# Two-layer hybrid S5 and gated-linear-attention trunk: row halves alternate in the attention output, single-chunk position adds, a reordered first front

### What is the reference?

```python
h = rmsnorm(x, p['norm_g']) * (1.0 + scale) + shift
u_a, gate_a, q, k, v, gate_b, g_low, m_a, m_b = jnp.split(h @ p['w_in'], ...)
# branch A: diagonal complex scan in both directions (u_a), GELU, GLU, silu(gate_a)
# branch B: gated linear attention, 4 heads (DK 64, DV 128), both directions
    o_intra = jnp.einsum('bnhij,bnjhe->bnihe', scores, v)          # masked scores inside a chunk
    o_inter = jnp.einsum('bnihd,bnhde->bnihe', q * jnp.exp(b), s_start)
o = rmsnorm(o_f + jnp.flip(o_b, 1), gla_norm_g) * silu(gate_b)
merged = sigmoid(m_a) * (y_a @ w_pa) + sigmoid(m_b) * (y_b @ w_pb)
x = x + gate * (merged @ w_o)            # before layer 0: xs = x_sample + grid_pos_embed
```

### What does the change do?

Three parts. (1) The output stage is one loop over 16 units (c, tt, half) instead of two loops over items (h2, tt). A unit has both heads of two chunks: its scores and its products with SH are issued with h2 innermost, so that successive matmuls read partitions 0 to 63 and 64 to 127 and write different banks; scores use two banks instead of four, sums four banks instead of two, the norm of an item is asked for two units later, and the loops of c = 0 and c = 1 are joined. (2) The position embedding of layer 0's wo is added in 32 pieces of 128x512 instead of 8 of 128x2048, 12 of them at the last six merge steps and 20 within wo. (3) In the first front the norms of tiles 0 to 2 come ahead of the table piece B1, only B0 to B2 are done in the front, B3 to B7 and the Z pieces are laid anew into the u, x and gate stages; DVE writes hT for tiles 1 and 2 and half of tile 3 (all four were ACT's), and the stores of GTc and K are issued apart.

```diff
-    NBF = 4
+    NBF = 2
...
+    IN_U = [{2: [("B", 3, 0), ("B", 3, 1)], 4: [("B", 4, 0), ("B", 4, 1)], 6: [("B", 5, 0), ("B", 5, 1)], 8: [("B", 6, 0), ("B", 6, 1)], 10: [("B", 7, 0), ("B", 7, 1)], 12: [("Z", 0, 0)], 13: [("Z", 0, 1)], 15: [("Z", 1, 0)]},
...
+    IN_X = [{0: [("Z", 1, 1)], 1: [("Z", 2, 0)], 3: [("Z", 2, 1)], 5: [("Z", 3, 0)], 7: [("Z", 3, 1)], 10: [("Z", 4, 0)], 11: [("Z", 4, 1)], 14: [("Z", 5, 0)], 15: [("Z", 5, 1)]},
...
+    IN_G = [{0: [("Z", 6, 0)], 1: [("Z", 6, 1)], 4: [("Z", 7, 0)], 5: [("Z", 7, 1)]}, {}]
...
+    def dve_norm_out(tt, xt):
+        for c in range(4 if tt == NTT - 1 else 0, 8):
+            dve.wait_ge(s_nx, 0, tt, c // 4)
+            ins = dve.on(dve.i.tensor_scalar(hTs(c, tt * 512, 512), xt[:, c * 512:(c + 1) * 512], gs[:, c:c + 1], modv[:, c:c + 1], ALU.mult, ALU.add), s_mod, 0, "gs")
+        s_hTd.inc(ins, tt)
...
-        for c in range(8):
+        for c in range(4 if tt == NTT - 1 else 8):
...
-    FRONT = [("m", 0), ("m", 1), ("x", 0), ("D", 0), ("n", 0), ("B", 0), ("m", 2), ("x", 1), ("D", 1), ("n", 1), ("B", 1), ("m", 3), ("x", 2), ("D", 2), ("n", 2), ("B", 2),
-             ("m", 4), ("m", 5), ("m", 6), ("m", 7), ("x", 3), ("mod", 0), ("D", 3), ("sq", 3), ("h", 0), ("rt", 3), ("B", 3), ("h", 1), ("h", 2), ("B", 4), ("h", 3), ("D", 4), ("D", 5), ("D", 6), ("D", 7)]
+    FRONT = [("m", 0), ("m", 1), ("x", 0), ("D", 0), ("n", 0), ("B", 0), ("m", 2), ("x", 1), ("D", 1), ("n", 1), ("m", 3), ("x", 2), ("x", 3), ("D", 2), ("n", 2), ("B", 1),
+             ("m", 4), ("m", 5), ("m", 6), ("m", 7), ("sq", 3), ("mod", 0), ("h", 0), ("H", 1), ("H", 2), ("rt", 3), ("h", 3), ("H", 3), ("B", 2), ("D", 3), ("D", 4), ("D", 5), ("D", 6), ("D", 7)]
...
+        def scores(g):
+            c, tt, half = unit(g)
...
+                pe.wait_ge(s_pm, l, g - 1, 1)
+            for nl in range(2):
+                n = tt * 4 + half * 2 + nl
+                for d in range(2):
+                    col = (nl * 2 + d) * 128
+                    for h2 in range(2):
+                        mm = pe.i.matmul(PS[h2][:, col:col + 128], KE[c][d][h2 * 64:(h2 + 1) * 64, n * 128:(n + 1) * 128], QE[c][d][h2 * 64:(h2 + 1) * 64, n * 128:(n + 1) * 128], start=True, stop=True)
...
+        for g in range(NU):
+            if g < NU // 2:
+                pe_st(l, 1, 2 * g)
+            if g + 1 < NU:
+                scores(g + 1)
+            if g >= 2:
+                norm(g - 2)
+            if g < NU // 2:
+                pe_st(l, 1, 2 * g + 1)
+            sums(g)
+        norm(NU - 2)
+        norm(NU - 1)
...
+    POS_MERGE = {58: [0, 1], 59: [2, 3], 60: [4, 5], 61: [6, 7], 62: [8, 9], 63: [10, 11]}
+    POS_WO = {0: [12], 1: [13, 14], 2: [15], 3: [16, 17], 4: [18], 5: [19, 20], 6: [21], 7: [22, 23],
+              8: [24], 10: [25], 12: [26], 14: [27], 16: [28], 18: [29], 20: [30], 22: [31]}
...
-            if l == 0 and q in (57, 62):
-                dve_pos_wo({57: 0, 62: 1}[q])
+            if l == 0 and q in POS_MERGE:
+                for n in POS_MERGE[q]:
+                    dve_pos_wo(n)
```

More of the change, by code:

```diff
@@ L374, in build @@
     s_hT = stream("hT_done")
+    s_hTd = stream("hT_dve")
     s_tv = stream("tab_v")
@@ L441, in build @@
     s_xos = [stream("xo_st%d" % i, 16) for i in range(NTT)]
-    IN_U = [{0: [("B", 5, 0), ("B", 5, 1)], 5: [("B", 6, 0), ("B", 6, 1)], 8: [("B", 7, 0), ("B", 7, 1)], 11: [("Z", 0, 0)], 12: [("Z", 0, 1)], 14: [("Z", 1, 0)], 15: [("Z", 1, 1)]},
+    IN_U = [{2: [("B", 3, 0), ("B", 3, 1)], 4: [("B", 4, 0), ("B", 4, 1)], 6: [("B", 5, 0), ("B", 5, 1)], 8: [("B", 6, 0), ("B", 6, 1)], 10: [("B", 7, 0), ("B", 7, 1)], 12: [("Z", 0, 0)], 13: [("Z", 0, 1)], 15: [("Z", 1, 0)]},
             {4: [("Z", 2, 0)], 5: [("Z", 2, 1)], 8: [("Z", 3, 0)], 9: [("Z", 3, 1)], 12: [("Z", 4, 0)], 13: [("Z", 4, 1)], 15: [("Z", 5, 0)]}]
-    IN_X = [{0: [("Z", 2, 0)], 1: [("Z", 2, 1)], 6: [("Z", 3, 0)], 7: [("Z", 3, 1)], 12: [("Z", 4, 0)], 13: [("Z", 4, 1)]},
+    IN_X = [{0: [("Z", 1, 1)], 1: [("Z", 2, 0)], 3: [("Z", 2, 1)], 5: [("Z", 3, 0)], 7: [("Z", 3, 1)], 10: [("Z", 4, 0)], 11: [("Z", 4, 1)], 14: [("Z", 5, 0)], 15: [("Z", 5, 1)]},
             {0: [("Z", 5, 1)], 3: [("Z", 6, 0)], 4: [("Z", 6, 1)], 10: [("Z", 7, 0)], 11: [("Z", 7, 1)]}]
-    IN_G = [{1: [("Z", 5, 0)], 2: [("Z", 5, 1)], 5: [("Z", 6, 0)], 6: [("Z", 6, 1)], 9: [("Z", 7, 0)], 10: [("Z", 7, 1)]}, {}]
+    IN_G = [{0: [("Z", 6, 0)], 1: [("Z", 6, 1)], 4: [("Z", 7, 0)], 5: [("Z", 7, 1)]}, {}]
     blocks = []
@@ L643, in sp_z, with sp_gt_out, sp_k_out @@
     def sp_z(l, b):
+        sp_gt_out(l, b)
+        sp_k_out(l, b)
+    def sp_gt_out(l, b):
         jq, d = b // 2, b % 2
-        gtc, kb = g_tiles(l, b)
+        gtc = g_tiles(l, b)[0]
         sp.wait_ge(s_tv, l, "GTc", b)
         s_tgo[d].inc(sp.i.dma_start(out=TB_GT[l][d].ap()[:, jq * 2048:(jq + 1) * 2048], in_=gtc[:]), l, b)
+    def sp_k_out(l, b):
+        jq, d = b // 2, b % 2
+        kb = g_tiles(l, b)[1]
         sp.wait_ge(s_ta, l, "K", b, 1)
@@ L666, in sp_bt_in @@
         if l == 0:
-            sp.wait_ge(s_hT, 0, 2)
+            sp.wait_ge(s_hTd, 2)
         else:
@@ L1186, in pe_u @@
             pe.wait_ge(s_nrt, 0, NTT - 1)
+            pe.wait_ge(s_hTd, NTT - 1)
         wv = [pe_w("u", l, wb) for wb in range(2)]
@@ L1219, in s5_space @@
             eng.wait_ge(s_hT, 0, NTT - 1)
+            eng.wait_ge(s_hTd, NTT - 1)
     def act_u(l):
@@ L1710, in act_st @@
                 s_gp.inc(act.i.activation(SX[si][:], Tc[:], AF.Copy, scale=EBL[c][d][:, pv:pv + 1]), l, c, kp, d)
[L1714 to L1730, removed]
+    NU = 4 * NTT
@@ new lines, in unit, with item, sum_bank, unit_sums @@
+    def unit(g):
+        c, u = divmod(g, 2 * NTT)
+        return c, u // 2, u % 2
+    def item(m):
+        c, tt, h2 = unit(m)
+        return c, h2, tt
+    def sum_bank(m):
+        return 2 + (m // 2 % 2) * 2 + m % 2
+    def unit_sums(g):
+        c, tt, half = unit(g)
+        return (c, 1, tt) if half else (c, "u", tt)
+    def pe_out(l):
+        def scores(g):
+            c, tt, half = unit(g)
+            if g == 0:
+                pe.wait_ge(s_lgv, l, 1, 1, NTT - 2, "KE")
+            else:
+                pe.wait_ge(s_pm, l, g - 1, 1)
[5 more added lines that the diff above has]
+                        mm = pe.i.matmul(PS[h2][:, col:col + 128], KE[c][d][h2 * 64:(h2 + 1) * 64, n * 128:(n + 1) * 128], QE[c][d][h2 * 64:(h2 + 1) * 64, n * 128:(n + 1) * 128], start=True, stop=True)
+            s_scm.inc(mm, l, g)
+        def norm(m):
+            pe.wait_ge(s_oa, l, *item(m), "sq")
+            if m == 0:
+                pe.wait_ge(s_qe, l, 1, "v", NT - 1)
+            else:
+                pe.wait_ge(s_oa, l, *item(m - 1), "ln")
+            s_onm.inc(pe.i.matmul(PS[6][:], onesH[:], OSQ[m % 2][:], start=True, stop=True), l, *item(m))
+        def sums(g):
+            c, tt, half = unit(g)
+            if g % (2 * NTT) == 0:
+                for d in range(2):
+                    pe.wait_ge(s_sa, l, c, NT - 1, d)
+            if g == 0:
+                pe.wait_ge(s_lgv, l, 1, 1, NTT - 1, "KE")
+            elif g == 2:
+                pe.wait_ge(s_lga, l, 1, 1, NTT - 1, "sp")
+                pe.wait_ge(s_kte, l, 1, NTT - 1)
+            elif half == 0:
+                pe.wait_ge(s_ow, l, g - 3)
+            for nl in range(2):
+                n = tt * 4 + half * 2 + nl
+                col = (half * 2 + nl) * 128
+                for d in range(2):
+                    for h2 in range(2):
+                        pe.i.matmul(PS[sum_bank(c * 2 * NTT + tt * 2 + h2)][:, col:col + 128], SH[c][d][h2 * 64:(h2 + 1) * 64, n * 128:(n + 1) * 128], QE[c][d][h2 * 64:(h2 + 1) * 64, n * 128:(n + 1) * 128],
+                                    start=((half, nl, d) == (0, 0, 0)), stop=False)
+            for h2 in range(2):
+                pe.wait_ge(s_pm, l, g, h2)
@@ L1777, in pe_out @@
-        for d in range(2):
-            pe.wait_ge(s_sa, l, c, NT - 1, d)
-        scores(0)
[L1780 to L1809, removed]
-                step(tab)
[L1811 to L1819, removed]
@@ L1821, in dve_out @@
-    def dve_out(l, c, tab=None):
-        v = dve.i
[L1823 to L1834, removed]
+                        pc = (nl * 2 + d) * 128
@@ new lines, in sums @@
+                        mm = pe.i.matmul(PS[sum_bank(c * 2 * NTT + tt * 2 + h2)][:, col:col + 128], VT[c][:, n * 256 + h2 * 128: n * 256 + (h2 + 1) * 128], PM[(g % 2) * 2 + h2][:, pc:pc + 128], start=False, stop=((half, nl, d) == (1, 1, 1)))
+                if half == 1:
+                    s_om.inc(mm, l, c, h2, tt)
+            if half == 0:
+                s_om.inc(mm, l, c, "u", tt)
+        scores(0)
+        for g in range(NU):
[8 more added lines that the diff above has]
+            sums(g)
@@ new lines, in pe_out, with act_out, root, square @@
+        norm(NU - 2)
+        norm(NU - 1)
+    def act_out(l, tab):
+        def root(m):
```

(104 more changed lines are left out.)

### Where does the old version spend its time?

One profiled execution on the slowest core, in us unless ns is written; L12 is line 12 of the kernel. 1 busy time (PEld: TensorE's weight loads), 2 busy tenths in 40 slices (PEclk: granted clock), 3 DMA queues, 4 the chain that ended last, 5 costly groups with the idle time before them and its releaser, 6 DMA issues.

```text
span 1404.2 us, 21284 instructions; the slowest of 8 cores (1388.0 to 1404.2 us)
## 1 busy us (share of the span) xinstructions
PE 1127.4 (80%) x7648; PEld 626.2 (45%) x7648; DVE 938.9 (67%) x1402; ACT 666.5 (47%) x1150; POOL 120.1 (9%) x175
## 2 busy tenths in 40 slices
PE   0323999947878786899979798997898788999995
PEld 0213864424444553444424386444455454444442
DVE  5887689964436668979556774995556766245455
ACT  2348664544537664233315747355577663222242
POOL 2810000000120003000000000000000000000000
PEclk9856999978989655999989889998999756999998
DMA  8996548952792122356883864944112311368114
GB/s 172 198 139 128 145 104 124 125 74 66 87 142 43 36 59 30 70 80 101 197 170 118 167 195 91 145 51 116 25 17 37 61 43 38 45 141 181 16 65 175
DMA packets 181398, 141.09 MB, mean 100 GB/s; under 512 B 53744, under 2 KB 154672, under 8 KB 180272
## 3 DMA queue, kind: packets, MB, share of 16 engines
q1 hardware_dynamic: 94736, 98.74, 28.1%
q0 software_dynamic: 86560, 41.00, 25.6%
HBM read 136.96 MB, written 43.75 MB: 129 GB/s over the span
## 4 chain that ended last, share of the span: by engine, by line
PE 49%; DVE 25%; ACT 11%; DMA 8%; issue 6%; SPq 0%; DVEq 0%; ACTq 0%; POOL 0%; POOLq 0%
PE ps L1931 9%; PE ps L2004 7%; PE ps L1933 5%; PE ps L1194 4%; PE ps L1499 3%; DVE T L1284 3%; DMA mb<-w_mod 3%; DVE T L1286 3%; PE ps L1440 2%; PE ps L1142 2%; DMA tb_bt<-stg 2%; PE ps L1506 2%; DVE T L1285 2%; ACT hT L857 2%; DVE E L1292 1%
## 5 line engine op out<-in xcount | busy, mean ns | idle before, releaser
L1931 PE MATMUL ps<-hT,wbf 128*128 128x512 bf16 x768 | 182.7, 381 | 9.9 <-DVE tAb L1974 7.8
L1953 ACT ACTIVATE sg<-ps 128x512 f32<-128x512 f32 x96 | 57.3, 597 | 185.0 <-PE ps L1933 182.4
L2004 PE MATMUL ps<-mg,wbf 128*128 128x512 bf16 x512 | 116.4, 390 | 7.8 <-DVE mg L1975 7.8
L1931 PEld LDWEIGHTS ps<-hT,wbf 128*128 128x128 bf16 x768 | 73.7, 98 | 100.5 <-issue 17.1
L1362 PE MATMUL ps<-hT,wbf 128*128 128x512 bf16 x512 | 111.9, 379 | 0.0
L534 POOL DMA_DIRECT2D wbf<-w_in x42 | 37.0, 883 | 784.4 <-PE ps L1933 253.1
L1974 DVE TENSOR_TENSOR tAb<-sg,ps 128x512 f32<-128x512 f32 x64 | 43.9, 686 | 61.4 <-ACT sg L1953 60.5
L2004 PEld LDWEIGHTS ps<-mg,wbf 128*128 128x128 bf16 x512 | 51.0, 100 | 72.2 <-issue 14.8
L2044 DVE SCALAR_TENSOR_TENSOR xo<-ps,gate_l,xo 128x512 f32<-128x512 f32 x64 | 46.7, 747 | 46.9 <-PE ps L2004 46.5
L1194 PE MATMUL ps<-wbf,hT 128*128 128x256 bf16 x512 | 63.2, 286 | 18.0 <-ACT hT L2059 9.8
L1362 PEld LDWEIGHTS ps<-hT,wbf 128*128 128x128 bf16 x512 | 49.4, 98 | 59.9 <-issue 1.2
(11 more groups left out here) (271 smaller groups left out, 2223.6 us busy)
## 6 DMA issues: line engine op xcount, KB each, us to landing
wbf<-w_in POOLq DMA_DIRECT2D x32, 512.0 KB, 8.9
xt<-x SPq DMA_DIRECT2D x4, 2048.0 KB, 45.2
tb_bt<-stg SPq DMA_DIRECT2D x32, 256.0 KB, 3.2
Bt<-tb_bt SPq DMA_DIRECT2D x8, 1024.0 KB, 9.2
GT<-tb_gt SPq DMA_DIRECT2D x16, 512.0 KB, 7.6
mb<-w_mod POOLq DMA_DIRECT2D x16, 512.0 KB, 13.3
xo<-x SPq DMA_DIRECT2D x4, 2048.0 KB, 23.0
xs_scr<-xo SPq DMA_DIRECT2D x4, 2048.0 KB, 10.0
```

The lines of the kernel that those rows point to most:

```text
L1931: pe.i.matmul(b1[:], wm[:, kt, oc2 * 128:(oc2 + 1) * 128], hTs(kt, tt * 512, 512), start=(kt == 0), stop=(kt == 7))
L1953: s_ma.inc(act.i.activation(SG[q % 2][:], PS[(q % 2) * 2][:], AF.Sigmoid), l, part, b, oc2, tt)
L2004: mm = pe.i.matmul(PS[q % 6][:], wv[oc // 2][:, kt, (oc % 2) * 128:(oc % 2 + 1) * 128], mg[:, kt * T + tt * 512: kt * T + (tt + 1) * 512], ...
```

### How fast was the old version?

| what | value |
|---|---|
| median of 3 runs (lowest, highest) | 1405.28 us (1404.12, 1449.44) |
| profiled execution: time, span of the slowest core | 1405.25 us, 1404.2 us (cores 1388.0 to 1404.2) |
| busy share PE / DVE / ACT | 80% / 67% / 47% |
| granted PE clock, 450 to 510, 510 to 600, 1100 to 1200 us | 0.65, 0.70, 0.59 |
| DMA share, 0 to 131 us | 0.93 |
| first u projection matmul on the chain | 130.71 us |
| S5 chain of layer 0, first step on the chain | 209.56 us |
| Pm (mask) on DVE, one of 64 | 683 ns |
| ors, then yb on DVE, in the chain near 1178 us | 0.76, 0.70 us |
| position add xo<-xo,pet, one of 8 (128x2048) | 2282 ns |

### What happened to the run time?

Faster: a run takes 1.2% less time than it did.

| | before | changed |
|---|---|---|
| undisturbed runs of the first comparison | 1403.94 to 1405.28 us | 1387.54, 1388.47 us |
| ratio, 95% interval | 1 | 0.9877 [0.9855, 0.9898] |
| profiled execution: slowest core; median of the cores | 1404.2; 1396.7 us | 1386.5; 1379.7 us |
| mean granted PE clock, cores | 0.868 to 0.874 | 0.882 to 0.893 |

What follows compares the result with a forecast made beforehand. The prediction took three stages, each bound by something else, with the S5 chain setting its stage's end and DVE limiting c = 1 of the output stage. 1405 - 22 - 14 - 4 = 1365 us, range 1345 to 1386.

Steps and rivals of the forecast that it cites:

- 22 us from the front: Front of layer 0: u projection starts near 108 us, S5 chain near 180 to 190, gain arrives at stage end: -22 us.
- 14 from the output stage: Output stage, both layers together: overlapping row halves, a shorter serial loop at c = 0 and no loop joint: -14 us.
- 4 from the position adds: Layer 0's position adds: 32 pieces cost the same DVE time, but no 4.56 us block stops PE: -4 us.
- the sum for the tables: Front, DVE: five BtT tables (four instructions of about 1.23 us) and eight GTc tables remain, about 70 us.
- the forecast of 180 to 190 us: Layer 0: the S5 chain, which starts after the last GTp at 208.24 us, could start near 180 to 190.
- The rival named in the prediction: Front bound by loads and DVE, PE waits for tables, short matmuls don't overlap: 1412 us; within 2% had 0.24.
- the mechanism: Output stage: matmuls on alternating row halves overlap; eight 256-column ones take 1.03 us, four on all rows 0.97.
- the rival's last point: Output stage: short 128-column matmuls don't overlap because their weight loads are as long; part of the 1412 us case.
- 5 us in c = 1: Layer 1's output stage, c = 1: repeat falls from 3.47 us to about 2.85: -5 us.
- 8 times 0.5 us at c = 0: Output stage, c = 0: the serial loop loses half of the scores, about 0.5 us in each of 8.
- the limit named: Output stage, c = 1: PE falls toward 2.5 us, two masks and the scaling make DVE the limit at about 2.85.

### Why was the prediction wrong?

The forecast was 1365 us (1345 to 1386), with 22 us from the front, 14 from the output stage and 4 from the position adds; the measured ratio, 0.9877 [0.9855, 0.9898], is 17 us, to 1388 us. The direction was right; the front gave less than half of what was forecast and the output stage little more than half, and for the position adds the runs leave it open between nothing and some 3 of the 4 us.

**Main cause.** The new front starts the u projection 21 us sooner (129.5 to 108.3 us in the median of the cores, forecast 108), but DVE still has 13 tables of five instructions, 6.3 us each, to compute before the serial S5 chain may start, and that work sets the pace: the chain starts at 199.9 instead of 208.6 us and the y products at 292.8 instead of 300.7. The front alone, in the kernel before, gave just that (chain at 199.4, y products at 292.5 us, ratio 0.9967 [0.9938, 0.9995]). With one of the five DVE instructions of each GTc table left out of the changed kernel, 9.8 us of work, the chain started 6.0 us sooner still.

**The step that failed in the front** is the sum for the tables. The prediction put them at about 70 us, with four instructions of 1.23 us in a BtT table. There are five: 5 tables every 6.31 us and 8 every 6.38 us make 82.6 us. These 12.6 us are nearly all of what the front fell short by (22 us forecast, 8.7 us at the start of the chain). Counted from 108.3 us, DVE cannot be done before 190.9 us, even with no stop, so that the forecast of 180 to 190 us was out of reach; stops of 9.7 us on the slowest core, 8.09 us of it for a Z piece that PE reaches only behind the u transposes, bring it near the measured 199.9. Of the 8.7 us, 7.9 reach the y products. The rival named in the prediction, that the front is bound by its loads, and that DVE's work and PE's waits for tables inside the u stage eat the gain, was half true: the u projection did start 21 us sooner, but the stretch from u to x grew from 45.1 to 56.7 us.

**Output stage: the mechanism was right in layer 1, layer 0 was missed.** That matmuls on the two row halves run side by side was read from the S5 output stage of before, and holds: eight scores matmuls went from 0.96 to 0.54 us, with 107 ns from one matmul to the next of the same half in both. So the rival's last point, that short 128-column matmuls don't overlap, did not come true. Layer 1's stage fell by 7.5 us (79.4 to 71.9). The prediction's terms, 5 us in c = 1 and 8 times 0.5 us at c = 0, make 9 us a layer, though it wrote 14 for both without saying why. In c = 1 a unit went from 3.47 to 2.83 us on average, forecast 2.85; that the number fits is in part luck, as the chain runs there for the most part through the square, norm matmul, Ln and Exp of one item at a time, every 2.65 to 2.86 us, and not through DVE, the limit named. At c = 0 one item went from 5.49 to 5.07 us (scores at 1108.19 and 1113.68 us before, at 1111.11 and 1116.18 now). With the halves kept apart by matmuls on all rows this stage took 88.5 us and the kernel 1415 us. That order also makes more changes between 64 and 128 rows, about 0.4 us in each of 16 units; taken off (an estimate) that leaves about 82 us, still no less than the 79.4 before, so it is the overlap that pays and not the joined loops. **The step that failed in the output stage** is that layer 0 was counted like layer 1. There the stage stayed at 87.8 against 88.5 us, and at 88.2 with this part alone. Its second half belongs to the next layer's tables. Windows of the slowest cores, from the first scores to about the first table instruction and from there to the merge, before and changed (us from start to end, length, PE, PEld, DVE, ACT, POOL busy, granted clock, DMA share, GB/s):

```profile
466.90:522.40 55.50, 42.34 (x333) 28.84 (x330) 36.30 (x77) 33.35 (x81) 0.00 (x0) 0.51 0.16 45
522.40:555.40 33.00, 19.55 (x136) 13.01 (x137) 27.50 (x58) 17.02 (x24) 10.78 (x30) 0.50 0.03 9
```

```profile
457.70:512.30 54.60, 28.70 (x325) 18.37 (x328) 34.90 (x73) 31.07 (x78) 0.00 (x0) 0.59 0.14 40
512.30:545.60 33.30, 14.70 (x133) 8.91 (x137) 29.11 (x60) 19.46 (x29) 10.59 (x30) 0.50 0.07 19
```

PE is busy 13.6 us less in the first window and 4.9 us less in the second, and the first became 0.9 us shorter, the second 0.3 us longer. The second holds DVE's table steps (29 of 33 us busy). The first ends only when the tables' parameters are loaded, which waits for the last item of c = 0. In the changed order that item is scaled only in the second step of c = 1, and the chain of waits shows the engines standing before that load:

```profile
506.42 0.70 DVE yb L1860
507.24 0.34 SPq L631
...
509.05 3.04 DMA Dcol<-s_d
512.11 0.24 ACT ldt L1091
```

The load of ldt, one of the parameters, is issued 49.7 us after the first scores before (at 516.6 us) and 49.9 us after them now (at 507.6). This reading of layer 0 is from the two traces; no run tested it alone.

**Position adds: right where they act, in part lost behind them.** The merge of layer 0 became 5.0 us shorter (forecast 4 in all). On core 0 PE waited 5.3 us for tAb (DVE's product in the merge) and 5.5 us for the last sum before wo; it now waits 2.9 and 2.3. But the next layer's stretch from u to x became 3.9 us longer (four cores took 45.7 to 46.7 us, the others 51.0 to 52.5). With this part alone it became 6.7 us longer, and the ratio was 1.0000 [0.9967, 1.0032], though over all its undisturbed executions the cores ended 3.3 us sooner in the median; whether this part alone gains 0 or some 3 us is not settled. The chain of waits of the changed kernel shows what the stretch waits for on the slowest core:

```profile
798.00 20.43 DMA tb_gt<-GTp
```

A 512 KB store of a table, 4.4 us in the median of layer 0 before, takes 20.43 us here, and DVE needs its buffer. That it shares the queues with the stores of x and the weight loads close behind wo is the likely reason; no run took these away.

**The sum.** In the profiled executions the parts alone (front, output stage, position adds) move the end of the cores by 6.7, 7.9 and 0 us in the median, and the whole change by 17.0. The same median averaged over all undisturbed executions (9, 7 and 8 against 21 of the kernel before) moves by 7.9, 8.4 and 3.3 us, 19.6 together, and by 18.7 for the whole change (2 executions of another comparison). With executions of one kernel some 1.5 us apart, the parts add up within the noise. The forecast had 22, 14 and 4 us.

### What carries over to other kernels?

When a stage is made to start sooner, add up what each engine still has to do before the next serial step, instruction by instruction, and don't let the forecast of that step fall below this sum: here it was 108 + 83 us and that alone bounded the gain at less than what was forecast. Where a stage holds work of the next one, as the table steps here, shortening the stage's own engine can buy nothing until those steps and their loads move too; layer 0 gained 0.7 us where layer 1 gained 7.5. A few microseconds gained ahead of a stage that waits for stores in flight can be given back to those stores in part.

### What did the runs show of the hardware?

- Matmuls on rows 0 to 63 and 64 to 127 run side by side also when four of one half are issued before four of the other: with all four of one head (one half) issued before those of the other the eight records start in pairs 13 to 14 ns apart, 82 to 107 ns from pair to pair, and take as long as in alternation (0.55 and 0.54 us in the chains of waits, 1386.7 against 1388.0 us for the kernel). The records don't name the rows; that the pairs join the two halves is inferred from the kernel before, where eight on one half start 107 ns apart, and from the run in which a matmul on all rows between the halves ended the pairing. The Trainium skill, "TensorE: Matmul & The Clock Gate", section "The mechanism" of its part on packing small matmuls, says that tiles on different row groups overlap, which these runs confirm, and that matmuls keep strict program order in start and end; the pairs seen here, if they join the two halves, don't fit the second, and the measurement decides.
- A change between matmuls on 64 and on 128 rows costs PE about one more 128-column matmul at a granted clock of 0.50: four take 0.54 us and eight 0.96 us from the start of the group to that of the next, 107 ns a matmul and as much again. Where a group on all rows follows another on all rows no such cost shows, though this was seen at a granted clock of 1.0 alone: sixteen 128-column matmuls take 0.89 us from their start to that of the next group (115.59 to 116.48 us in the changed kernel), 56 ns each.
- PE was granted 0.50 (1.2 GHz) in c = 1 of layer 1 before, though it was busy for the whole of a 21 us window (20.99 us), and 0.78 on average in the changed kernel, where it was busy 10.65 of 18 us; some groups of eight scores matmuls there ran at 2.4 GHz, with records of 0.40 us where those at 1.2 GHz have 0.61. So a part of layer 1's gain may be the clock's; no run took the two apart.
